# State-space exponents as the minimum of two prefix-sum differences, z products in eight parts, norm rows scaled in halves

### What does this kernel compute?

```python
def rms_norm(x, g):
    return x * rsqrt(mean(x * x, axis=-1) + EPS) * g

# state space, one direction; the other works on flipped inputs, and both are added
adt = dt * a                                  # a is negative
a_cs = jnp.cumsum(adt, axis=-1)               # inside a chunk of 128 tokens
seg = a_cs[..., :, None] - a_cs[..., None, :]
decay_in = jnp.exp(jnp.where(tri, seg, -jnp.inf))
cb = jnp.einsum("bclgn,bcsgn->bcgls", cc, bc)
y_diag = jnp.einsum("bcgls,bcgrls,bcsgrp->bclgrp", cb, decay_in, xd)
...
y = y_fwd + y_bwd + d_skip * xs
return rms_norm(y * silu(z), ssd_norm)
```

### Which lines change?

The exponents are no longer summed from masked segments. The prefix sums of both directions are turned once into sixteen rows each; per unit eight small products spread a head's row over 128 partitions, forward in one bank and backward in another. ScalarE adds minus the backward column sum, VectorE subtracts the forward one and takes the minimum. ScalarE does all dt products. The z products go by token block in eight parts, are copied raw, and the silu comes after the units. In four of the norms' blocks the rows are scaled in halves ahead of plain transposes, in the first norm as whole rows.

```diff
+        CUM_FROM = [area(17968 + 2 * 64 + SSDH * j, 64) for j in range(4)]
...
-        UNIT = [area(8192 + 1024 * j, 1024) for j in range(3)]
+        UNIT = [area(8192 + 512 * j, 512) for j in range(3)]
+        CUMT = area(9728, 256)
+        MINUS_B, PLUS_F = area(9984, 32), area(10016, 32)
+        EB = [area(10240 + 512 * j, 512) for j in range(2)]
...
-            def turn(out, x, tb, scaled):
-
-                if scaled:
-                    return nc.tensor.matmul(out, x, XN[:, tb * D:tb * D + P], start=True, stop=True)
-                return nc.tensor.transpose(out, x, ident)
...
+                        if rest and c == 4:
+                            pe.wait_ge(sem("xn_rest"), rest + tb)
+                        ins = nc.tensor.transpose(PS[:, bank + 2 * tb + c // 4, (c % 4) * P:(c % 4 + 1) * P],
+                                                  t3(src, 2)[:, tb, c * P:(c + 1) * P], ident)
...
+            for c in range(NTB):
+                for d in range(2):
+                    ins = nc.tensor.matmul(PS[64 * d:64 * d + 64, 4, 256 + c * P:256 + (c + 1) * P], CUM_FROM[2 * c + d], ident, start=True,
+                                           stop=True)
+            ins.then_inc(sem("cum_ps"), 1)
...
             def exponents(v):
 
-                pe.wait_ge(sem("segments"), v + 1)
+                q, c = UNITS[v]
+                if v >= 1:
+                    pe.wait_ge(sem("b_sb"), v)
                 if v >= 2:
                     pe.wait_ge(sem("w_ssd"), v - 1)
-                nc.tensor.matmul(PS[:, 4 + v % 2, :], cc(C_GT), UNIT[v % 3][:, 0:512], start=True, stop=False)
-                nc.tensor.matmul(PS[:, 4 + v % 2, :], cc(C_LT), UNIT[v % 3][:, 512:1024], start=False, stop=True).then_inc(sem("e_ps"), 1)
+                for i in range(4):
+                    h = 4 * q + i
+                    for d in range(2):
+                        row = 64 * d
+                        ins = nc.tensor.matmul(PS[:, (4 + v % 2, 7)[d], i * P:(i + 1) * P],
+                                               ident[row:row + SSDH, row + h:row + h + 1].to_broadcast([SSDH, P]),
+                                               CUMT[row:row + SSDH, c * P:(c + 1) * P], start=True, stop=True)
+                ins.then_inc(sem("e_ps"), 1)
...
+            def z_rows(v):
+
+                g, tb, half = v // 4, v // 2 % 2, v % 2
+                if half == 0 and v:
+                    pe.wait_ge(sem("z_sb"), v // 2)
+                arrived(("z", g, half))
+                ins = group_rows(("z", g, half), XNT, half, tb, 6)
+                if tb:
+                    ins.then_inc(sem("w_used"), 1)
+                elif half:
+                    ins.then_inc(sem("mid_ps"), 1)
 
             pe.wait_ge(sem("attT"), 4)
-            exponents(0), exponents(1)
+            pe.wait_ge(sem("cum_done"), 2)
+            pe.wait_ge(sem("cb"), 1)
+            exponents(0)
             pe.wait_ge(sem("xs"), 1)
-            pe.wait_ge(sem("cb"), 1)
             for v in range(len(UNITS)):
-                if v in FILL:
-                    g, half = divmod(FILL.index(v), 2)
-                    if (g, half) == (1, 0):
-                        pe.wait_ge(sem("z_sb"), 1)
-                    half_group("z", g, half, XNT, lambda tb: 6 + tb)
+                if v + 1 < len(UNITS):
+                    exponents(v + 1)
+                z_rows(v)
                 within_chunk(v)
...
-            pe.wait_ge(sem("z_sb"), 2)
+            pe.wait_ge(sem("z_sb"), 4)
+            pe.wait_ge(sem("b_sb"), len(UNITS))
...
-            keep_busy(3, 4)
+            block_transposes(XN, NORM_BANK[5], "xnT_ps", "xn", 2 * 5, (0,), rest=3)
+            keep_busy(2, 4)
...
+            def second_half_scaled(tb):
+
+                cols = slice(tb * D + 512, (tb + 1) * D)
+                act.wait_ge(sem("root_inv"), tb + 1)
+                nc.scalar.activation(XN[:, cols], X[:, cols], ACT.Copy, scale=stat[:, 6 + tb:7 + tb]).then_inc(sem("xn_rest"), 1)
...
-                for d in ((0, 1) if v in BOTH_ON_ACT else (1,)):
+                for d in range(2):
...
+            split_to(number[("z", 1, 1)])
+
+            def backward_part(v):
+
+                q, c = UNITS[v]
+                act.wait_ge(sem("e_ps"), v + 1)
+                for i in range(4):
+                    col = c * SSDH + 4 * q + i
+                    ins = nc.scalar.activation(EB[v % 2][:, i * P:(i + 1) * P], PS[:, 7, i * P:(i + 1) * P], ACT.Identity,
+                                               bias=MINUS_B[:, col:col + 1])
+                ins.then_inc(sem("b_sb"), 1)
+
+            backward_part(0)
             for v in range(len(UNITS)):
-                act.wait_ge(sem("e_ps"), v + 1)
+                if v + 1 < len(UNITS):
+                    backward_part(v + 1)
+                act.wait_ge(sem("e_min"), v + 1)
                 nc.scalar.activation(PS[:, 4 + v % 2, :], PS[:, 4 + v % 2, :], ACT.Exp).then_inc(sem("e_exp"), 1)
                 if v + 1 < len(UNITS):
                     backward_dt(v + 1)
-                if v - 1 in (FILL[1], FILL[3]):
-                    g = FILL.index(v - 1) // 2
-                    act.wait_ge(sem("w_used"), place[("z", g, 1)] + 1)
-                    nc.scalar.activation(z4[:, :, g * 512:(g + 1) * 512], PS[:, 6:8, :], ACT.Silu).then_inc(sem("z_sb"), 1)
-                if v in FILL:
-                    split_to(number[("z", 0, 0)] + FILL.index(v) + 3)
+                if v % 2:
+                    g, tb = v // 4, v // 2 % 2
+                    if tb:
+                        act.wait_ge(sem("w_used"), place[("z", g, 1)] + 1)
+                    else:
+                        act.wait_ge(sem("mid_ps"), 2 + g)
+                    nc.scalar.activation(z4[:, tb, g * 512:(g + 1) * 512], PS[:, 6, :], ACT.Copy).then_inc(sem("z_sb"), 1)
+                if v in (3, 4, 7):
+                    split_to(number[("z", 1, 1)] + (3, 4, 7).index(v) + 1)
+            for g in range(2):
+                if g == 0:
+                    act.wait_ge(sem("z_sb"), 4)
+                z = z4[:, :, g * 512:(g + 1) * 512]
+                nc.scalar.activation(z, z, ACT.Silu).then_inc(sem("z_sb"), 1)
...
-            def diagonal(tb, unit):
-
-                link(V.reciprocal(stat[:, 6 + tb:7 + tb], stat[:, 2 + tb:3 + tb]))
-                return ts(XN[:, tb * D:tb * D + P], unit, stat[:, 6 + tb:7 + tb], None, ALU.mult)
-
-            def norm(i):
+            def scaled_half(tb, h, factor):
+
+                cols = slice(tb * D + 512 * h, tb * D + 512 * h + 512)
+                return tt(XN[:, cols], X[:, cols], factor.to_broadcast([P, 512]), ALU.mult)
+
+            def norm(i, src=X, dst=XN):
                 for tb in range(NTB):
                     dve.wait_ge(sem("rms"), 2 * i + tb + 1)
-                    diagonal(tb, ident).then_inc(sem("xn"), 1)
+                    link(V.reciprocal(stat[:, 6 + tb:7 + tb], stat[:, 2 + tb:3 + tb]))
+                    ts(dst[:, tb * D:(tb + 1) * D], src[:, tb * D:(tb + 1) * D], stat[:, 6 + tb:7 + tb], None, ALU.mult).then_inc(sem("xn"), 1)
...
+                factor = PS[:, 7, 508 + tb:509 + tb]
+                V.reciprocal(stat[:, 6 + tb:7 + tb], stat[:, 2 + tb:3 + tb]).then_inc(sem("root_inv"), 1)
+                link(V.reciprocal(factor, stat[:, 2 + tb:3 + tb]))
+                scaled_half(tb, 0, factor).then_inc(sem("xn"), 1)
...
+            ts(t3(MINUS_B, 2), t3(CUM, 2)[:, :, SSDH:2 * SSDH], -1.0, None, ALU.mult)
+            V.tensor_copy(t3(PLUS_F, 2), t3(CUM, 2)[:, :, 0:SSDH])
...
-            def segments(v):
-
-                q, c = UNITS[v]
-                if v >= 3:
-                    dve.wait_ge(sem("y_ssd"), v - 2)
-                for d, mask in ((0, C_LE), (1, C_GE)):
-                    ins = tt(UNIT[v % 3][:, d * 512:(d + 1) * 512].rearrange("p (i n) -> p i n", i=4), bcast(cc(mask), 4),
-                             spread_last(adt[:, c, d * 16 + 4 * q:d * 16 + 4 * q + 4], P), ALU.mult)
-                ins.then_inc(sem("segments"), 1)
-
-            segments(0), segments(1)
...
-            segments(2)
+            dve.wait_ge(sem("cum_ps"), 2)
+            V.tensor_copy(CUMT[0:SSDH, :], PS[0:SSDH, 4, 256:512])
+            V.tensor_copy(CUMT[64:64 + SSDH, :], PS[64:64 + SSDH, 4, 256:512]).then_inc(sem("cum_done"), 1)
...
-                cbf = CBM[:, (q // 2) * 768 + 128 + 256 * c:(q // 2) * 768 + 256 + 256 * c]
-                if v in BOTH_ON_ACT:
-                    ins = tt(DTCB[v % 2], DTCB[v % 2], FORWARD[v % 2], ALU.add)
-                for i in range(0 if v in BOTH_ON_ACT else 4):
-                    g = DTCB[v % 2][:, i * P:(i + 1) * P]
-                    ins = stt(g, cbf, dt[:, c, 4 * q + i:4 * q + i + 1], g, ALU.mult, ALU.add)
+                ins = tt(DTCB[v % 2], DTCB[v % 2], FORWARD[v % 2], ALU.add)
                 ins.then_inc(sem("dve_step"), 1)
                 count[0] += 1
                 both_done[v] = count[0]
 
+            def lesser(v):
+
```

(114 more changed lines are left out.)

### What does the profiler show before the change?

One profiled execution on the slowest core, in us unless ns is written; L12 is line 12 of the kernel. 1 busy time (PEld: TensorE's weight loads), 2 busy tenths in 40 slices (PEclk: granted clock), 3 DMA queues, 4 the chain that ended last, 5 costly groups with the idle time before them and its releaser, 6 DMA issues.

```text
span 1565.4 us, 18723 instructions
## 1 busy us (share of the span) xinstructions
PE 1461.1 (93%) x7522; PEld 835.1 (53%) x7523; DVE 478.2 (31%) x850; ACT 423.0 (27%) x570; POOL 454.3 (29%) x356
## 2 busy tenths in 40 slices
PE   8999999998898998898998898988999999999998
PEld 7887533333333333333333333333699767799986
DVE  6526411111111111111111111111457584345211
ACT  6354300101001001001101001001754775453332
POOL 6836000000000000000000000000869655779994
PEclk9999999999999999999999999999999999999999
DMA  9534899999999999999999999999665323645540
GB/s 349 201 109 147 364 427 427 427 426 428 426 427 428 426 427 428 427 425 428 428 427 426 426 428 427 427 428 413 233 200 176 131 73 136 197 145 189 189 162 27
DMA packets 93511, 502.32 MB, mean 321 GB/s; under 512 B 8123, under 2 KB 38451, under 8 KB 66675
## 3 DMA queue, kind: packets, MB, share of 16 engines
q1 hardware_dynamic: 91936, 498.71, 78.8%
q10 hardware_dynamic: 1491, 2.36, 0.5%
HBM read 500.00 MB, written 1.05 MB: 320 GB/s over the span
## 4 chain that ended last, share of the span: by engine, by line
PE 62%; DMA 28%; DVE 5%; ACT 2%; issue 2%; POOL 1%; SPq 0%; DVEq 0%; ACTq 0%
DMA ring<-in_w_up_gate 26%; PE PS L955 18%; PE PS L590 10%; PE PS L592 9%; PE PS L591 9%; PE PS L973 7%; PE PS L916 1%; DMA ring<-in_w_ple_gate 1%; POOL w_low L2465 1%; PE PS L597 1%; PE PS L962 1%; DVE arena L2097 1%; DVE arena L2100 1%; DVE arena L2095 1%; ACT arena L1540 1%
## 5 line engine op out<-in xcount | busy, mean ns | idle before, releaser
L2465 POOL TENSOR_TENSOR w_low<-ring,w_high 128x512 fp32r<-128x512 f32 (+1 forms) x344 | 444.2, 1330 | 1090.4 <-ACT w_high L1382 1090.4
L955 PE MATMUL PS<-ring,arena 128*64 128x512 f32 x1792 | 406.5, 605 | 22.0 <-DMA ring<-in_w_up_gate 21.5
L955 PEld LDWEIGHTS PS<-ring,arena 128*64 128x64 f32 x1792 | 126.1, 139 | 284.6 <-issue 245.4
L973 PE MATMUL PS<-ring,arena 128*64 128x512 f32 x1024 | 238.7, 621 | 28.2 <-ACT arena L1540 28.2
L1531 ACT ACTIVATE arena<-arena 128x512 f32<-128x512 f32 x32 | 20.1, 630 | 761.7 <-DVE arena L2094 761.7
L1382 ACT ACTIVATE w_high<-ring 128x2048 fp32r<-128x2048 f32 (+2 forms) x87 | 162.2, 1880 | 100.9 <-PE PS L592 79.7
L973 PEld LDWEIGHTS PS<-ring,arena 128*64 128x64 f32 x1024 | 76.0, 142 | 168.8 <-issue 168.8
L2094 DVE TENSOR_SCALAR arena<-PS 128x512 f32<-128x512 f32 x32 | 22.1, 692 | 460.6 <-PE PS L955 460.6
L590 PE MATMUL PS<-w_high,XNT_h 128*128 128x512 f32 (+2 forms) x352 | 137.6, 391 | 1.9 <-DVE XNT_l L1810 1.6
L591 PE MATMUL PS<-w_low,XNT_h 128*128 128x512 f32 (+2 forms) x368 | 138.8, 377 | 0.0
L592 PE MATMUL PS<-w_high,XNT_l 128*128 128x512 f32 (+2 forms) x352 | 132.6, 377 | 0.0
(11 more groups left out here) (383 smaller groups left out, 1553.0 us busy)
## 6 DMA issues: line engine op xcount, KB each, us to landing
ring<-in_w_up_gate SPq DMA_DIRECT2D x112, 2048.0 KB, 22.8
ring<-in_w_down SPq DMA_DIRECT2D x64, 2048.0 KB, 21.2
ring<-in_w_in SPq DMA_DIRECT2D x34, 1024.0 KB, 6.1
ring<-in_w_gate_up SPq DMA_DIRECT2D x22, 1024.0 KB, 5.1
arena<-in_w_up_gate SPq DMA_DIRECT2D x16, 1024.0 KB, 21.2
cst<-in_w_up_gate SPq DMA_DIRECT2D x16, 1024.0 KB, 24.2
ring<-in_w_down SPq DMA_DIRECT2D x11, 1024.0 KB, 4.7
ring<-in_w_out SPq DMA_DIRECT2D x8, 1024.0 KB, 5.0
```

The lines of the kernel that those rows point to most:

```text
L955: ins = nc.tensor.matmul(PS[64 * (n % 2):64 * (n % 2) + 64, 4 + n // 2, :], x, w[:, n * 512:(n + 1) * 512], start=False, stop=c == KC - 1, ...
L973: ins = nc.tensor.matmul(PS[64 * n:64 * n + 64, 7, :], lhs, w[:, k, n * 512:(n + 1) * 512], start=(j, k) == (0, 0), stop=(j, k) == (1, 3))
L2465: ins = nc.gpsimd.tensor_tensor(LOW[raw_slot(key)][:, at], slot(raw_slot(key))[:, at], high_of(m)[:, at].bitcast(F32), ALU.subtract)
```

### How long did it take before?

| what | before |
|---|---|
| median of three runs | 1564.83 us (1562.99 to 1566.85) |
| the profiled execution's own time | 1567.19 us |
| its span | 1565.4 us |
| mean granted TensorE clock | 0.984 |
| TensorE matmul busy | 1461.1 us, 93% |
| VectorE busy | 478.2 us, 31% |
| ScalarE busy | 423.0 us, 27% |
| GpSimd busy | 454.3 us, 29% |

### Did it help?

About level: a run takes 0.49% more time than it did.

The changed kernel takes 1571.35 us (median of 6 runs, 1570.71 to 1575.22) against 1564.74 us for the kernel before, measured beside it (6 runs). The ratio is 1.0049, with a 95% interval of 1.0039 to 1.0059: 6.6 us slower.

A forecast was written before the change was run, and what follows sets the result against it. The prediction took the state-space stage to be held by ScalarE and TensorE together. It summed +1.5 us there, -2.4 us for the norms and -1.5 us for the first norm to -2.4 us: 1562.5 us, range 1555 to 1569.

The forecast's parts named there:

- TensorE's exponents cost 2 us more, or half of it: State-space units: eight 128x128 products per unit replace two wide ones, 2 us more over eight units, maybe half if operands overlap.
- the stage holds near its old length, 1.5 us longer: State-space stage: ScalarE's 41 us for eight units, starting later, and TensorE keep it near about 47 us, +1.5 us.
- finer z parts fill TensorE's gaps: State-space units: smaller z products fill TensorE's idle time and keep the +1.5 us from being worse; no separate size.
- the norms gain 2.4 us and the first norm 1.5 us: Row norms: plain transposes save about 0.6 us in each of four blocks, 2.4 us; first norm about 1.5 us.
- The way to slower: State-space units: each becomes a closed loop with ScalarE waiting; 1 us more per unit gives 1571 us; slower overall 0.18.

### Why was the prediction wrong?

**The main cause.** The new state-space part makes TensorE wait at the start of the units, and the waits cost a second time through the clock. With that part of the change alone the kernel took 1570.38 us against 1563.57 us for the kernel before (ratio 1.0038, interval 1.0023 to 1.0053); the whole change has 1.0049 (1.0039 to 1.0059), and the new norms alone 1.0001 (0.9992 to 1.0011). From the first CB product to the first product across chunks the stage grew from 48.2 to 53.3 us. TensorE's waits in it rose from 1.56 us to 7.28 us (2.65 for the CB masks, 3.27 for the first backward part, 0.84 and 0.52 later). Behind the first two the granted clock stood at 0.50, the 1.2 GHz level, where before the change it stood at 1.00, the 2.4 GHz level. At half rate two sets of exponents took 2.08 us each in place of 1.16, twelve z products 5.4 us in place of 3.0, and the first unit's product 0.2 us more: 4.5 us in all. The kernel before lost about 1.6 us in this way, behind its gap of 1.56 us. So waits add 5.7 us and half rate 2.9 us; the stage grew by 5.0 us, which leaves about 3.6 us that the cheaper exponents gave back, net of what the z products in eight parts and the units' output products took more (about 1.8 us, an estimate from their starts in the traces). This division is read from one trace of each kernel.

**What shows it.** With filler products in the two gaps, and ScalarE's weight split moved behind the first backward part, nothing else changed, the clock stayed at 1.00 through the stage, the stage fell from 53.3 to 49.95 us and the kernel took 1568.07 us (ratio 1.0016, interval 1.0002 to 1.0029). That is 3.3 of the 5.0 us that the stage had lost, and the kernel's loss fell from 0.49% to 0.16%. What is left is the start: the first unit's product still came 13.9 us after the first CB product, against 10.7 us before the change, and the rest of the stage took 36.0 us against 37.6. With filler alone the kernel took 1570.46 us: a gap of 0.97 us remained, and the clock fell behind it. The Trainium skill, "TensorE: Matmul & The Clock Gate", the part on the clock gate, says that the engine's recent activity decides between the 1.2 and the 2.4 GHz level. The traces here agree: in the changed kernel the clock was 0.50 from 1260 to 1270 us, behind and between the waits of 2.65 and 3.27 us, and 1.00 from 1275 us on, after the first z part and the first unit's product had run without a wait.

**That TensorE's exponents cost 2 us more, or half of it.** Wrong in sign. Sixteen records took 1.09 us per unit at full clock against 1.77 us before, 5.4 us less over eight units. I had priced them by 128-row products (2.05 us for sixteen) and only mentioned that the sixteen-row operands might overlap.

**That the stage holds near its old length, 1.5 us longer.** This step failed: it grew by 5.0 us. I added up the engines' loads, 5.1 us per unit and 41 us for eight. Those loads were about right: the seven units after the first took 36.1 us, 5.2 each, and 37.6 us before (3.2 us of which were its own gap and the half rate behind it). What I left at a half sentence was the start: the first exponents wait for the CB masks, and the second for eight dt pieces, a weight split of 1.8 us and the first backward part on ScalarE, one behind the other. Only then can ScalarE do the second backward part, load its table and take the first exponential, 14.5 us after the first CB product, where it stood at 7.1 us before. The first unit's product came 17.2 us after the first CB product, 10.7 us before the change. I gave no price to that and none to the clock behind it.

**That finer z parts fill TensorE's gaps.** Not where it counted. The first z part stands in TensorE's queue behind the second exponents, which are what waits. In the kernel before, exponents that needed no CB masks ran in that time, and the first z products behind them.

**That the norms gain 2.4 us and the first norm 1.5 us.** This step failed too, and by size it is the larger one: 3.9 us counted, nothing measured. A plain transpose of a block took 1.09 us in place of 2.05, as counted. But from the first low weight part of the side gate to the CB products the kernel took 152.65 us with new norms and 152.70 us with old ones, and from the transposes behind the state-space part to the end 254.11 and 254.18 us. In the first of these norms ScalarE became the link that ends last behind the shorter transposes: it scales the second half, loads a table (1.28 us) and then writes the high parts. What took the gain in the last norm stays open. At the very start the first weight product did come at 14.22 us in place of 15.64, but near 102 us the two kernels stood 0.25 us apart; what closed the distance stays open.

**The sum.** The forecast missed by 8.9 us (1562.5 against 1571.35). The stage accounts for 3.5 us of it and the norms for 3.9. Places that had no term account for 0.9 more: the turned prefix sums (0.59 us) and the silu behind the units (0.33 us).

**The way to slower.** I named 1571 us for a closed loop that costs 1 us more in each unit. That the time was 1571.35 us is luck: the units after the first were no longer than before, the start was. A little of that loop is there: TensorE waited 0.84 and 0.52 us for VectorE ahead of the fifth and the sixth unit's product, while ScalarE was busy without a break.

### What carries over to other kernels?

Sum the loads of the engines for the steady part, and then walk the first round: what can TensorE do while the first result makes its way through ScalarE and VectorE? If the answer is nothing, price the wait and also the work behind it at half rate, and look for independent products to put ahead of the waiting ones in its queue. The kernel before had such an order; no run here tried it with the new exponents. Making one engine faster or lighter in a tightly packed stage can open a gap of a microsecond on TensorE and cost more than it gave.

### What did the runs show of the hardware?

- Gaps of 0.97, 1.17, 1.30 and 1.32 us on TensorE were each followed by a stretch at half rate, yet one of 0.99 us was not. A gap of 0.83 to 0.85 us ahead of the fifth unit's product stands in all six traces with the new exponents: it was followed by half rate in two of them (with the state-space part alone, and with filler alone) and not in the other four. Such a stretch cost 1.5 to 3 us. So a short gap may cost three microseconds or nothing, and a single trace does not tell which.
- Products with sixteen rows whose operands lie alternately at partitions 0 and 64 took 1.09 us for sixteen records of 128 columns at full clock, where products of 128 rows took 2.05 us. That they overlap because of their place was not tried separately.
- Four VectorE pieces of 128x128 with both inputs in SBUF took 1.13 us alone and 4.58 us while GpSimd was busy all the time (1284.48 to 1295.08 us). The Trainium skill, "GPSIMD Engine Reference", section 1 on specifications, says that GpSimd shares its SBUF interfaces with VectorE and that the two contend when VectorE has two SBUF inputs. These rows agree.
